# Prompt attention, output projection, norm and routing in one stage, and slot lists from one-hot products

**Profiler page.** One profiled execution on the slowest core, in us unless ns is written; L12 is line 12 of the kernel. 1 busy time (PEld: TensorE's weight loads), 2 busy tenths in 40 slices (PEclk: granted clock), 3 DMA queues, 4 the chain that ended last, 5 costly groups with the idle time before them and its releaser, 6 DMA issues. The chain is left out here.

```text
span 2315.7 us, 26776 instructions
## 1 busy us (share of the span) xinstructions
PE 1859.6 (80%) x10007; PEld 1060.6 (46%) x10007; DVE 706.9 (31%) x1698; ACT 450.6 (19%) x875; POOL 646.0 (28%) x657
## 2 busy tenths in 40 slices
PE   3999999899839888898446989959992399999980
PEld 2555533354338555563134455634441255555540
DVE  3233300000022555553273455533334011111116
ACT  3444210000021111111002233321110022222211
POOL 1255655576301323333000000000003233333313
PEclk9999999999957999998655577779985599999995
DMA  7488888898732999999535000022110798888846
GB/s 264 144 265 265 266 299 318 303 346 303 256 116 74 362 358 353 376 367 380 187 142 191 10 5 9 5 62 82 67 51 10 268 364 296 309 325 300 329 139 254
DMA packets 173744, 510.49 MB, mean 220 GB/s; under 512 B 42566, under 2 KB 64626, under 8 KB 148509
## 3 DMA queue, kind: packets, MB, share of 16 engines
q0 software_dynamic: 71536, 349.78, 40.4%
q1 hardware_dynamic: 81619, 143.33, 18.4%
q10 hardware_dynamic: 20466, 15.74, 2.1%
HBM read 556.85 MB, written 53.60 MB: 264 GB/s over the span
## 5 line engine op out<-in xcount | busy, mean ns | idle before, releaser
L206 POOL DMA_INDIRECT sd_ring<-in_cache_kT,sd_kidx x320 | 321.2, 1004 | 292.3 <-PE ps L245 172.2
L741 PE MATMUL ps<-pj_w_row,pj_xT 128*128 128x512 f32 (+1 forms) x640 | 233.7, 519 | 0.0
L2088 PE MATMUL ps<-ex_w_gu,ex_xT 128*64 128x256 f32 x2048 | 232.4, 380 | 0.0
L210 POOL DMA_INDIRECT sd_ring<-in_cache_v,sd_vidx x128 | 124.7, 974 | 375.8 <-PE ps L280 357.6
L2088 PEld LDWEIGHTS ps<-ex_w_gu,ex_xT 128*64 128x64 f32 x2048 | 147.0, 137 | 101.2 <-issue 36.3
L1741 POOL DMA_DIRECT2D scr_hn<-mx_hn x9 | 4.9, 542 | 626.9 <-DVE mx_hn L1792 626.9
L709 PE MATMUL ps<-pj_xT,pj_w_ch 128*128 128x352 f32 x576 | 177.4, 461 | 1.6 <-ACT pj_xT L519 1.6
L741 PEld LDWEIGHTS ps<-pj_w_row,pj_xT 128*128 128x128 f32 x640 | 119.9, 192 | 121.1 <-issue 113.9
L280 PE MATMUL ps<-sd_ring,sd_wT 128*32 128x512 f32 x1024 | 146.3, 651 | 31.7 <-DMA sd_ring<-in_cache_v,sd_vidx 31.7
L2110 PE MATMUL ps<-w_out,ex_hhT 128*64 128x512 f32 x512 | 124.0, 605 | 24.5 <-DVE ex_hhT L2061 24.5
L1890 PE MATMUL ps<-w_out,mx_mixT 128*128 128x512 f32 x288 | 141.6, 655 | 2.2 <-ACT mx_mixT L1754 2.2
(11 more groups left out here) (387 smaller groups left out, 2450.8 us busy)
## 6 DMA issues: line engine op xcount, KB each, us to landing
sd_ring<-in_cache_kT SPq DMA_DIRECT2D x192, 256.0 KB
scr_ys<-ex_y SPq DMA_DIRECT2D x128, 128.0 KB, 5.4
pj_w_row<-in_w_row SPq DMA_DIRECT2D x3, 2048.0 KB, 13.6
pj_w_ch<-in_w_ch SPq DMA_DIRECT2D x12, 512.0 KB, 3.5
scr_qkvT<-pj_work ACTq DMA_DIRECT2D x12, 512.0 KB, 5.9
scr_proj<-pj_work ACTq DMA_DIRECT2D x24, 256.0 KB, 2.0
gd_qkv<-scr_qkvT SPq DMA_DIRECT2D x8, 768.0 KB, 9.5
sd_ring<-in_cache_kT,sd_kidx POOLq DMA_INDIRECT x320
```

What stands on the lines that cost most here:

```text
L206: pool.indirect_dma_start(out=self.ring[:, slot, j * H * P:(j + 1) * H * P], out_offset=None, in_=self.A["cache_kT"], in_offset=bass.Indir ...
L210: pool.indirect_dma_start(out=self.ring[:, slot, :], out_offset=None, in_=self.A["cache_v"].rearrange("g (l a) c -> (g l) (a c)", a=CHUNK) ...
L741: last = pe.matmul(ps[:, 1 + g % 4, 0:w], xT[:, c, t * P:(t + 1) * P], wr[:, c, at:at + w], start=(c == 0), stop=(c == KD - 1))
L2088: last = pe.matmul(ps[i * ST:(i + 1) * ST, b, 0:2 * HF], rows[:, c, :], w_gu[:, l, c, i, :], start=(c == 0), stop=(c == KD - 1))
```

**Starting point.**

- median of 3 runs: 2310.84 us (2307.51 to 2314.61)
- profiled execution: 2317.32 us, its span 2315.7 us
- PE busy, whole span: 1859.6 us (80%)
- DVE, ACT, POOL busy: 706.9, 450.6, 646.0 us
- PE's mean granted clock: 0.861 of 2.4 GHz
- sample DeltaNet step: about 1140 to 1225.7 us
- attention: 1225.7 to 1542
- projection, norm, routing, slot lists: 1542 to 1803
- experts: 1803 to 2258
- last sums and norm: 2258 to 2315.7

**Modification.** Attention and projection become one stage, `phase_attention_mix`.

- q and k are loaded, rotated, transposed and stored tile by tile, two tiles ahead, in the stage itself; the sample stage no longer does it. v is loaded at the start. PE waits for 20 constants at first, and for v and w_out after the first unit's scores.
- There are 33 units: 32 for tiles 0 to 7, and one for the last tile, whose four heads lie side by side in strips of 32 columns of the array.
- Scores alternate the two maps between the two row halves of the array, and each pair writes two different PSUM banks. PE waits until both exponentials of the unit before are done. The weights are one DVE pass; the first map's factor goes into the norm behind it.
- The projection of tile t-1 is cut into four pieces of four matmuls, one in each unit of tile t, between turning the weights and multiplying with v. The attention output stays in SBUF. Norm and logits of tile t-2 and routing of tile t-3 are spread over the units of tile t. All PSUM tiles to be copied (keys, queries, weights, outputs, logits) go through two banks in turn, copied by ACT.
- The slot list is made on chip: the slot number is split in a high part (32 values) and a low part (128), one-hot matrices are made of both on DVE, and 18 small PE products sum row number times one-hot into a 128 x 32 table, copied to `rows_of`. The 18 scatters, and the way of slots and weights through DRAM, are gone.
- The last tile works on 24 rows where it was 128.

```diff
-                all_rows = A["proj"][CONV_W - 1:CONV_W - 1 + RPAD, :].rearrange("(t p) c -> p t c", p=P)
-                for dst, src in [(cos[:], A["cos"]), (sin[:], A["sin"]), (all_qk[:], all_rows[:, :, C_DQ:C_DQ + 2 * H * DV])]:
-                    sp.dma_start(dst, src).then_inc(qk_loaded, 16)
-                sp.dma_start(vals[:], all_rows[:, :, C_DV:C_DV + H * DV]).then_inc(v_loaded, 16)
...
-                dve.wait_ge(qk_loaded, 48)
...
-                ch.done(v.tensor_tensor(rot[:, 0], x1, cb, ALU.mult))
-                ch.done(v.tensor_tensor(rot[:, 1], x2, sb_, ALU.mult))
-                ch.done(v.tensor_tensor(rot[:, 2], x2, cb, ALU.mult))
-                ch.link(v.tensor_tensor(rot[:, 3], x1, sb_, ALU.mult))
-                ch.done(v.tensor_tensor(x1, rot[:, 0], rot[:, 1], ALU.subtract))
-                v.tensor_tensor(x2, rot[:, 2], rot[:, 3], ALU.add).then_inc(rotated, 1)
...
+def phase_attention_mix(nc, ps, A, keep, w_out, x2, w_idx, rows_of, slot_c, wt):
...
+        SCORE_C = 1024
+        AV, X2B = 5, 6
+        TURN_BANKS = (4, 7)
+
+        units = [(t, h) for t in range(FULL) for h in range(H)] + [(FULL, 0)]
...
+                load_qk(0)
...
+                    sp.dma_start(dst, src).then_inc(c_loaded, 16)
+                load_qk(1)
+                sp.dma_start(vals[:, 0:FULL, :], rows[0:SEQ, C_DV:C_DV + HW].rearrange("(t p) c -> p t c", p=P)).then_inc(v_loaded, 16)
+                sp.dma_start(vals[0:N_META, FULL, :], rows[SEQ:LP, C_DV:C_DV + HW]).then_inc(v_loaded, 16)
+                for t in range(2):
+                    load_g(t)
+                    load_x(t)
                 sp.dma_start(w_out[:], A["w_out"].rearrange("(c p) n -> p c n", p=P)).then_inc(w_loaded, 16)
...
+                for n, (t, h) in enumerate(units[:-1]):
+                    if h == 0 and t >= 1:
+                        attended(t - 1)
+                    if h == 0 and t >= 2:
+                        square(t - 2)
+                    if n + 1 == LAST:
+                        for c in range(2):
+                            src = turned_in("s_tail", c)
+                            act.activation(s_tail[:, c, :], src[:, 0:N_META], ACT.Copy).then_inc(turned, 1)
+                    if h == 0:
+                        key(t + 1)
+                    if h == 1 and t >= 1:
+                        from_attention(t - 1)
+                    if h == 1 and t >= 2:
+                        normed(t - 2, 0)
+                    if h == 2 and t >= 2:
+                        normed(t - 2, 1)
+                    if h == 2:
+                        query(t + 1)
+                    if h == 3 and t >= 2:
+                        logits(t - 2)
+                    if h == 3:
+                        from_recurrence(t)
+                    for i in range(len(groups[n])):
+                        weights(n, i)
+                    for c in range(2):
+                        exp(n + 1, c)
+                    if h == 1 and t >= 3:
+                        routes(t - 3)
...
+                    ch.link(v.reciprocal(rcp[:, t % 2, h, :], sums[:]))
+                    ch.link(v.scalar_tensor_tensor(rho[:], rcp[:, t % 2, h, 1:2], sums[:, 0:1], coef[:, 1:2], ALU.mult, ALU.mult))
...
+                    v.scalar_tensor_tensor(w[:, n % 2, 0:wd], prob[:, 1, 0:wd], rho[:], prob[:, 0, 0:wd], ALU.mult, ALU.add).then_inc(w_ready, 1)
...
+                for n, (t, h) in enumerate(units[:-1]):
                     weights(n)
-                    if n + 1 < len(units):
-                        for c in range(2):
-                            maximum(n + 1, c)
-                    if h == 0 and t:
+                    for c in range(2):
+                        maximum(n + 1, c)
+                    if h == 0 and t >= 1:
                         norm(t - 1)
-                norm(last_tile)
+                    if h == 0 and t >= 2:
+                        hidden(t - 2)
+                    if h == 1 and t >= 3:
+                        route(t - 3)
+                    if h == 1 and t >= 1:
+                        residual(t - 1, 0)
+                    if h == 2 and t + 2 < TILES:
+                        rope(t + 2)
+                    if h == 3 and t >= 1:
+                        residual(t - 1, 1)
...
+                ch.done(v.tensor_scalar(slot_c[:], slot[:], float(SLOTS - 1), None, ALU.min))
+                ch.link(v.tensor_scalar(hi_i[:], slot_i[:], P.bit_length() - 1, None, ALU.logical_shift_right))
+                ch.link(v.tensor_copy(hi[:], hi_i[:]))
+                ch.link(v.scalar_tensor_tensor(lo[:], hi[:], -float(P), slot[:], ALU.mult, ALU.add))
+                ch.done(v.tensor_tensor(in_lo, bc(iota[:].rearrange("p (o j) -> p o j", o=1), P, 2 * TILES, P),
+                                        bc(lo[:].rearrange("p t (c o) -> p (t c) o", o=1), P, 2 * TILES, P), ALU.is_equal))
+                ch.link(v.tensor_tensor(in_hi, bc(iota[:, 0:PAIR_SLOTS].rearrange("p (o j) -> p o j", o=1), P, 2 * TILES, PAIR_SLOTS),
+                                        bc(hi[:].rearrange("p t (c o) -> p (t c) o", o=1), P, 2 * TILES, PAIR_SLOTS), ALU.is_equal))
+                by_tile = in_hi.rearrange("p (t c) j -> p t (c j)", c=2)
+                ch.link(v.tensor_tensor(by_tile, by_tile, bc(tok[:].rearrange("p (t o) -> p t o", o=1), P, TILES, 2 * PAIR_SLOTS), ALU.mult))
+                dve.sem_inc(oh_ready, 1)
...
+                dve.wait_ge(slot_ps, 1)
+                v.tensor_copy(rows_of[:], ps[:, 2, 0:PAIR_SLOTS]).then_inc(own_ready, 1)
...
+                def project(t, i, part):
+
+                    if part == 0:
+                        read("gdn", t)
+                        if t or i:
+                            pe.wait_ge(x2_ready, 2 * t + i)
+                    else:
+                        read("ao", t)
+                    for c in range(H * part, H * part + H):
+                        last = pe.matmul(ps[:, X2B, :], mixT[:, c, :], w_out[:, c, i * HALF_D:(i + 1) * HALF_D], start=(c == 0), stop=(c == KD - 1))
+                    if part:
+                        last.then_inc(x2_ps, 1)
...
+                def scores(n):
                     t, h = units[n]
                     wd = (t + 1) * P
+                    read("K", t)
+                    read("Q", t)
                     if n:
-                        pe.wait_ge(e_ready, 2 * n + c - 1)
-                    q = qT[DQ * c:DQ * (c + 1), h, t * P:(t + 1) * P]
+                        pe.wait_ge(e_ready, 2 * n)
+                    halves = [slice(DQ * c, DQ * (c + 1)) for c in range(2)]
                     for k0 in range(0, wd, 512):
                         k1 = min(k0 + 512, wd)
-                        pe.matmul(score_columns(c, k0, k1), q, KT[DQ * c:DQ * (c + 1), h, k0:k1], start=True, stop=k1 != wd, skip_group_check=True)
-                    pe.matmul(score_columns(c, wd - P, wd), ident[:], causal[:], start=False, stop=True, skip_group_check=True).then_inc(s_ps, 1)
+                        for c, r in enumerate(halves):
+                            pe.matmul(flat[:, c * SCORE_C + k0:c * SCORE_C + k1], qT[r, h, t * P:(t + 1) * P], KT[r, h, k0:k1],
+                                      start=True, stop=k1 != wd, skip_group_check=True)
+                    for c in range(2):
+                        pe.matmul(flat[:, c * SCORE_C + wd - P:c * SCORE_C + wd], ident[:], causal[:], start=False, stop=True, skip_group_check=True).then_inc(s_ps, 1)
...
+                pe.wait_ge(v_loaded, 32)
+                pe.wait_ge(w_loaded, 16)
+                for n, (t, h) in enumerate(units[:-1]):
+                    if n + 1 < LAST:
+                        scores(n + 1)
+                    else:
+                        scores_tail()
+                    if h == 0:
+                        key_or_query("K", t + 1)
+                    if h == 1 and t >= 1:
+                        from_attention(t - 1)
+                    if h == 1 and t >= 2:
+                        normed(t - 2, 0)
+                    if h == 2 and t >= 2:
+                        normed(t - 2, 1)
+                    if h == 2:
+                        key_or_query("Q", t + 1)
+                    if h == 3 and t >= 2:
+                        logits(t - 2)
+                    if h == 3:
+                        from_recurrence(t)
                     for i in range(len(groups[n])):
+                        turn_weights(n, i)
+                    if t:
+                        project(t - 1, h // 2, h % 2)
+                    for i in range(len(groups[n])):
                         weigh(n, i)
...
+                for u in range(2 * TILES):
+                    last = pe.matmul(ps[:, 2, 0:PAIR_SLOTS], in_lo[:, u, :], in_hi[:, u, :], start=(u == 0), stop=(u == 2 * TILES - 1))
+                last.then_inc(slot_ps, 1)
...
-                with nc.allow_non_contiguous_dma(reason="slot lists are 4 bytes per slot"):
```

(4 more changed lines are left out.)

911 lines of the change are left out of this document (516 added, 395 removed).

**Effect.** Faster: a run takes 9.2% less time than it did.

The changed kernel takes 2097.31 us (median of four runs, 2088.48 to 2098.81) where the kernel before took 2309.18 beside it: a ratio of 0.9076, with an interval of 0.904 to 0.9111. The forecast was 2157, with 2085 to 2235 as its whole range and 2125 to 2190 as its own part of it; the time lies in the whole range, and nearest to the first rival's 2102.

A forecast was written before the change was run, and what follows sets the result against it. PE, then a chain through DVE, then POOL and its transfers were taken as late in turn. Up to slot numbers -128, slot lists -22, last stage -4: -154 from 2317.3 is 2163, less 6.5 for the median: 2157 us, range 2085 to 2235.

The forecast's parts named there:

- the first rival: Merged stage: PE hardly idles, dense pieces keep the clock up, 257 us loop, tail 55, total 2102; chance 0.26.
- Work in tiles 1 to 7: PE's full-clock work in the merged loop: attention 108, projection 96, transposes and logits 32; 236 us in all.
- The rate: Share of full speed PE gets in tiles 1 to 7: 0.85 for projection, transposes, logits, 0.70 for attention; 305 us.
- The attention part (108): Attention's 108 us of PE work in tiles 1 to 7, put at 0.70 of full speed: 154 us.
- Covers: Projection and value products hide DVE and ACT chains in each unit; the 27 us of waiting for weights go.
- 1 to 2 us once a tile: PE idle time left in each tile's first unit, behind DVE's burst of norms before the next weights.
- The start: New stage up to tile 0's end: first scores near 1242, PE waits for w_out until 1257, end at 1273.
- The tail: After tiles 1 to 7 up to the slot numbers: 38 us with DVE's norms plus 24, 62 us (50 to 78).
- Slot lists and last stage: Slot numbers to first expert product 51 us for 73.5, -22 (-12 to -30); last stage's gather starts at once, -4.
- The second: Rival: row halves run one after the other, attention stays at 62%; tiles 1 to 7 take 374 us, total 2226; chance 0.25.
- The third: Rival: clock stays at 0.50 throughout because each unit has a wait; slower than before, total 2384; chance 0.04.
- The rule weighed against rows 3: Activity releases the throttled clock, so always-busy PE runs at full clock; the row shows PE busy 10.00 of 10 at 0.50.

The follow-up runs named there:

- e6: Kernel before, with the two maps' scores alternating between row halves and PE's order changed to suit (both exponentials first, weights turned after both scores): 2245.89 us, ratio 0.9715.
- e2: Changed kernel with all four projection pieces of a tile together in head 2's unit, none in the other three: 2155.95 us, ratio 0.9317.
- e5: Changed kernel with PE's wait for w_out moved from before the second unit's scores to the first projection piece: 2095.16 us, ratio 0.9055.
- e7: Changed kernel with tile 7's first projection piece and the last unit's turned weights ahead of tile 6's norm products in the tail: 2094.88 us, ratio 0.9047.
- e9: Kernel before, with only the one-hot slot lists, and list, slots and weights kept in SBUF: 2276.41 us, ratio 0.9848.
- e3: Changed kernel with each projection piece of tiles 0 to 7 cut to one of its four matmuls: 2050.73 us, ratio 0.8873.
- e11: Changed kernel with the two maps' scores one after the other and each projection piece cut to one of four matmuls: 2078.78 us, ratio 0.899.
- e1: Changed kernel with the two maps' scores one after the other again, the first's causal mask between them: 2138.41 us, ratio 0.9242.

**Why the prediction came out as it did.**

The structure was right: one merged stage bound by PE, halves side by side, slot lists and last stage as separate gains. What was mis-sized is how much of full speed PE gets. By its steps, forecast and measured:

- **Work in tiles 1 to 7.** 236 us at full clock; PE's 224.69 busy at 0.98 are 220. About 16 us too much, 21 of the 66 us of the loop at the rate forecast.
- **The rate, the term that was mis-sized.** "The attention part (108) lies between such pieces but is of the kind that ran at 0.50 while busy; I take 0.70" took the rate of attention before as a property of its instructions. It went with their order: with the halves side by side and the order that goes with it (e6) the attention had a clock of 0.85, in the merged loop every variant had 0.93 or more. The 0.85 for the projection, transposes and logits was low as well. 220 us of work in 238.5 is 0.92, the rival's figure; mine came to 0.77. That is 46 us of the loop's 66. What sets the clock, the runs leave open.
- **Covers.** Right in size: the 26.7 us on DVE's weights became 1.3 (e2: without spread pieces 34 us of idle time come back, though mostly at other waits), and "1 to 2 us once a tile" is 13.8 us over seven tiles. It lies elsewhere than forecast: 4.8 us are waits on ScalarE's copies of keys, 3.4 on DVE's norm of rows, 1.3 on the weights. DVE was busy 22 us a tile, not 31; the sum doesn't use that.
- **The start.** 1273 was forecast for tile 0's end, 1268 came, on a stage that started 9.5 us earlier: 4.6 us longer than worked out. The wait of 14.8 us for w_out lay in the 12 to 20 (e5 shows it is the transfers').
- **The tail.** 62 us forecast, 72.5 measured. Up to the last residual it is 52.0 us instead of 38: the norm of tile 6 alone holds PE for 7.46 us, where 6 were put in for DVE's norms together, and the clock was 0.90 there, where the 32 us were summed at full clock. From there to the slot numbers it is 20.5 instead of 24. e7 gives back 2.3.
- **Slot lists and last stage.** -27.5 for -22, and -3.9 for -4; e9 has both alone.

The rivals: the first has the time nearly right, by parts that cancel: its loop of 257 us is 18.5 too long, its tail of 55 is 17.5 too short. Its reason, that the dense pieces keep the clock up, holds at most for a quarter of them (e3, e11). The second (halves one after the other) is priced by e1 at 34 us with the clock kept, not the 69 that it stood above the forecast. The third decided from 58% of full speed down; the loop was at 92%. The rule weighed against rows 3, the Trainium skill's (TensorE: Matmul & The Clock Gate, The HAM clock gate) that activity releases the clock, was the better guide for the merged loop: 0.98 with PE busy 94%. It does not explain the 20.00 busy of 20 at 0.50 from 1271 on, nor the 17.71 busy of 20.21 at 0.50 behind the wait for w_out; there the measurements decide. The Trainium skill's factor of two for a contracted dimension of 64 (TensorEngine Tiling, Overview) agrees with this trace: 8 records in 1.92 us.

Where the 219.5 us of the profiles came from, as far as it can be parted: slot lists and last stage 31 (e9), the profile's own spread 9, the merged stage 180. Of that the halves with their order bring 69 in the kernel before (e6) and the halves 38 inside the merged stage (e1 undoes them), since there the clock is up anyway; spreading the pieces is worth 56 (e2). The parts don't add.

**What to carry to other kernels.**

A granted clock that a stretch had in one order of work is not a price of its instructions: when a change fills PE's gaps, work the new loop out at full clock as well, and let both be ends of the range. Independent dense work in small pieces between a softmax's steps was worth more than the same work in one block (56 us here), mostly by the idle time it covers; a few of these us belong to the block's own waits (6.6 in e2). Where a wait for a transfer is moved, look for the next instruction whose data lands behind that transfer: 11 of 14.8 us came back on another engine.

**What was not expected of the hardware.**

- The clock's return after a gap differs between orders of nearly the same products: in the kernel before, PE busy 20.00 of 20 us and 29.12 of 30 us did not bring it back from 0.50; e6, busy 4.42 of 5 and 8.33 of 10 us, was back within those 15. At its first fall e6 too took 20 us, and at the start of the merged stage the return took 15 us in one execution and 23 in another of the same kernel.
- The clock fell in e1 at 1371.7 though PE had been busy 9.75 of 9.75 us.
- With the row halves side by side and the order that goes with it, the clock rose too, in a kernel that had none to spare: 0.85 for 0.70, with more idle time (51 us for 29).
- Code in front of the change, the same in all variants, ended up to 15 us apart from one profile to the next (1226.0 to 1241.5).
